# A two-layer streaming encoder: feed-forward with thirds of the frames outermost

## What was changed

The three thirds are now the outermost loop of the feed-forward part. For each third the gate and up tiles of all 22 blocks run, two tiles a block, with the split result kept for all 22 blocks of that third; then each of the eight down products is accumulated over all 22 blocks in PSUM, in three weight pieces of 8, 7 and 7 blocks. Each weight tile is therefore loaded and split three times, once for each third, in four slots in which the raw tile lies where its low part goes. ScalarE takes the down result out of PSUM. The norm steps of a third are placed beside the gate and up tiles of the next one, and those of the mixer beside the first third; at the end of the second layer the finished blocks of earlier thirds are transposed and copied there too.

```diff
-FF_GROUPS = [5, 5, 4, 4, 4]
+NFF = D_FF // 128
+DOWN = (0, 8, 15, NFF)
...
-        FFM = max(FF_GROUPS)
-        ff_hi = at("ff_hi", [128, FFM, T], R1, F32R)
-        ff_lo = at("ff_lo", [128, FFM, T], R1 + FFM * T * 4, F32R)
+        ff_hi = at("ff_hi", [128, NFF, TW], R1, F32R)
+        ff_lo = at("ff_lo", [128, NFF, TW], R1 + NFF * TW * 4, F32R)
+        FS = R1 + 2 * NFF * TW * 4
...
+        spots = ((XE, XE + 4096), (FS, FS + 4096), (XE + 8192, XE + 16384), (XE + 12288, XE + 20480))
+        f_hi = [at(f"f_hi{i}", [128, KD, 128], a, F32R) for i, (a, _) in enumerate(spots)]
+        f_lo = [at(f"f_lo{i}", [128, KD, 128], b, F32R) for i, (_, b) in enumerate(spots)]
+        f_raw = [at(f"f_raw{i}", [128, KD, 128], b) for i, (_, b) in enumerate(spots)]
...
+                def put(slot, free, src, cut):
+                    sp.wait_ge(*free)
+                    for a, b in zip(cut, cut[1:]):
+                        sp.dma_start(f_raw[slot][:, a - cut[0]:b - cut[0], :], src[:, a:b, :]).then_inc(fw_loaded[slot], 16)
+
+                def gate_up(tt, m):
+                    for u in range(4):
...
+                        put(u, free, (wg, wu)[u % 2][:, :, c], (0, 3, 6, 8))
...
+                    with sp.Fori(0, 2) as q:
+                        for d in range(12):
+                            i0 = f_first(tt) + 2 * NFF + d
+                            a, b = DOWN[d % 3:d % 3 + 2]
+                            put(d % 4, (fp_done, q * 12 + (204 * layer + i0 + 1)), wd[:, :, bass.ds(q * 512 + 128 * (d // 3), 128)],
+                                (a, a + 3, b - 2, b))
 
...
+            def norm_of_ffn(layer, tq, u):
+
+                if u == 0:
+                    sum_y(3 + 4 * layer, tq)
+                if u == 1:
+                    spread(3 + 4 * layer, tq)
+                if layer == 0:
+                    if u == 7:
+                        sum_strips(4, tq)
+                    if u == 8:
+                        sum_x(4, tq)
+                    if u == 10:
+                        spread(4, tq)
+                elif u in (9, 11, 13):
+                    b = 2 * tq + (u - 9) // 2
+                    if b < 2 + 3 * tq:
+                        token_block(b)
+
             def ffn(layer):
...
+                g0, _, a0 = plan[f"gu{layer}"]
+                for tt in range(NTT):
+                    p = 3 * layer + tt
+
+                    def pair_up(m, tt=tt, p=p):
+                        for u in range(4):
+                            par, up = divmod(u, 2)
+                            w = (f_hi[u], f_lo[u])
+                            if isinstance(m, int) and m == 0:
+                                if tt == 0:
+                                    w = quad_w(g0, u)
+                                    pe.wait_ge(evac_act, a0 + CREDIT - 3 + u)
+                                    pe.wait_ge(lo_done, g0 + u + 1)
+                                else:
+                                    pe.wait_ge(f_y, 8 * p - 3 + u)
+                                if u == 0:
+                                    pe.wait_ge(hl_done, 6 + 12 * layer + 2 * tt + (1 if tt == 0 else 2))
...
-                    with pe.Fori(2 if n == 0 else 0, ff) as f:
-                        for tt in range(NTT):
-                            project(f * 2 + g0, g0 % 2, tt, h_hi, h_lo, KD, tt, (evac_dve, f * 3 + (d0 + CREDIT - 2 + tt)))
-                        for tt in range(NTT):
-                            project(f * 2 + (g0 + 1), (g0 + 1) % 2, tt, h_hi, h_lo, KD, tt, (evac_act, f * 3 + (a0 + CREDIT + 1 + tt)))
...
-                    if n < len(FF_GROUPS) - 1:
-                        with pe.Fori(0, KD // 2) as j:
-                            for par in range(2):
-                                for tt in range(NTT):
-                                    pe.wait_ge(fflo_done, nff - 2 + tt)
-                                    project(j * 2 + (g0 + par), (g0 + par) % 2, tt, ff_hi, ff_lo, ff, tt,
-                                            (evac_dve, j * 6 + (3 * par + d0 + tt + CREDIT - 2)))
-                        continue
-                    for s_ in range(24):
-                        tt, i = divmod(s_, 8)
-                        if i == 0:
-                            pe.wait_ge(fflo_done, nff - 2 + tt)
-                        project(g0 + i, down_w(g0, i), tt, ff_hi, ff_lo, ff, s_ % 3, (evac_dve, d0 + s_ + CREDIT - 2))
-                        norm_steps(3 + 4 * layer, s_ - 7, 2)
...
+                                pe.wait_ge(f_prod if up else f_sil, m * 2 + (NFF * p + par - 1))
+                            if tt or not isinstance(m, int) or m:
+                                pe.wait_ge(fw_lo, m * 4 + (200 * layer + f_first(tt) + u + 1))
+                            for half in range(2):
+                                if tt == 0 and isinstance(m, int) and m == 0 and u == 0 and half:
+                                    pe.wait_ge(hl_done, 6 + 12 * layer + 2)
+                                last = products(w, tt, h_hi, h_lo, range(4 * half, 4 * half + 4), f_bank(u), 0, KD - 1)
+                            last.then_inc(fp_done, 1)
+                            if isinstance(m, int):
+                                if tt == 0:
+                                    norm_of_mixer(layer, 4 * m + u)
+                                else:
+                                    norm_of_ffn(layer, tt - 1, 4 * m + u)
+
+                    for m in range(5):
+                        pair_up(m)
+                    with pe.Fori(5, NFF // 2) as m:
+                        pair_up(m)
+
+                    for j in range(KD):
+                        b_ = f_bank(j)
+                        if j == 0:
+                            pe.wait_ge(f_sil, NFF * p + NFF - 1)
+                        elif j >= 4:
+                            pe.wait_ge(f_y, 8 * p + j - 3)
+                        for t in range(3):
+                            if j == 0:
+                                pe.wait_ge(fflo_done, NFF * p + DOWN[t + 1])
+                            d = 3 * j + t
+                            pe.wait_ge(fw_lo, 200 * layer + f_first(tt) + 2 * NFF + d + 1)
+                            for k in range(DOWN[t], DOWN[t + 1]):
+                                wh, wl = f_hi[d % 4][:, k - DOWN[t]], f_lo[d % 4][:, k - DOWN[t]]
+                                nc.tensor.matmul(psum[:, b_, 0:TW], wh, ff_hi[:, k, :], start=k == 0, stop=False)
+                                nc.tensor.matmul(psum[:, b_, 0:TW], wh, ff_lo[:, k, :], start=False, stop=False)
+                                last = nc.tensor.matmul(psum[:, b_, 0:TW], wl, ff_hi[:, k, :], start=False, stop=k == NFF - 1)
+                            last.then_inc(fp_done, 1)
...
             for v, (tt, i) in enumerate(TRIO):
-                free = None if tt == 0 else (evac_act, a0 + CREDIT + 2 * tt - 1 + (i if i < 2 else 1))
-                project(g0 + i, trio_w(g0, i), tt, h_hi, h_lo, KD, trio_bank(i, tt), free, ready=12 + 2 * tt + 1)
-                late_norm_steps(3, v, 3)
+                if tt == 0:
+                    free = (f_y, (22, 23, 23)[i])
+                else:
+                    free = (evac_act, a0 + CREDIT + 2 * tt - 1 + (i if i < 2 else 1))
+                if v == 3:
+                    pe.wait_ge(f_y, 24)
+                if v < 5:
+                    project(g0 + i, trio_w(g0, i), tt, h_hi, h_lo, KD, trio_bank(i, tt), free)
+                elif v == 5:
+                    project(g0 + i, trio_w(g0, i), tt, h_hi, h_lo, KD, trio_bank(i, tt), free, part=0)
+                    sum_x(4, 2)
+                    project(g0 + i, trio_w(g0, i), tt, h_hi, h_lo, KD, trio_bank(i, tt), free, part=1)
+                    project(g0 + i, trio_w(g0, i), tt, h_hi, h_lo, KD, trio_bank(i, tt), free, part=2)
+                    spread(4, 2)
+                else:
+                    project(g0 + i, trio_w(g0, i), tt, h_hi, h_lo, KD, trio_bank(i, tt), free, ready=17)
+                if v == 0:
+                    sum_y(3, 2)
+                if v == 1:
+                    spread(3, 2)
+                if v == 4:
+                    sum_strips(4, 2)
...
+                def split_f(m, tt, d, kn=KD):
+                    act.wait_ge(fw_loaded[d % 4], m * 48 + 48 * ((200 * layer + f_first(tt) + d) // 4 + 1))
+                    A(f_hi[d % 4][:, 0:kn], f_raw[d % 4][:, 0:kn], ACT.Copy).then_inc(fw_hi, 1)
...
+                    def pair_up(m, last, tt=tt):
+                        first = isinstance(m, int) and m == 0
+                        if not first:
+                            high(m - 1, 1)
+                        quads = first and tt == 0
+                        if not quads:
+                            split_f(m, tt, 2)
+                        hook(m, 0)
+                        silu(m, 0)
+                        if not quads:
+                            split_f(m, tt, 3)
+                        hook(m, 1)
+                        high(m, 0)
```

(253 more changed lines are left out.)

481 lines of the change are left out of this document (103 added, 378 removed).

## The program it belongs to

```python
D_MODEL = 1024
D_FF = 2816
...
def swiglu(h, i, W):
    return (jax.nn.silu(h @ W['w_ffn_gate'][i]) * (h @ W['w_ffn_up'][i])) @ W['w_ffn_down'][i]

def trunk(x, c, caches, W):
    ...
    for i in range(DEPTH):
        ...
        x = x + gt1 * rmsnorm(y, g[1])
        h = rmsnorm(x, g[2]) * (1 + sc2) + sh2
        x = x + gt2 * rmsnorm(swiglu(h, i, W), g[3])
```

## Baseline

| | before |
|---|---|
| median time | 2989.1 us (2985.24 to 2990.25, 3 runs) |
| profiled execution, span | 2990.8 us |
| TensorE matmul busy | 2819.8 us (94%) |
| VectorE busy | 1180.8 us (39%) |
| ScalarE busy | 1045.1 us (35%) |
| DMA moved | 201.79 MB, 67 GB/s |
| chain that ended last | TensorE 86%, ScalarE 6%, VectorE 4% |

### Its profile

The page is one execution under the profiler, slowest core; times in us unless marked ns, Lnnn a source line. Parts: engine busy times, 40 slices in busy tenths (PEclk is TensorE's granted clock), DMA queues, the critical chain, the costliest instruction groups (busy, mean ns, idle before and its releaser), DMA issues.

```text
span 2990.8 us, 49753 instructions
## 1 busy us (share of the span) xinstructions
PE 2819.8 (94%) x18410; PEld 2627.9 (88%) x18410; DVE 1180.8 (39%) x2461; ACT 1045.1 (35%) x2091; POOL 64.0 (2%) x114
## 2 busy tenths in 40 slices
PE   6899999998999999999789999998989999999997
PEld 4656999997999999999678787887979999999997
DVE  4365554353322323333634343445442323232325
ACT  5454334344112121213545454555442121211224
POOL 0000000000000000000010000000000000000000
PEclk8999999999999999999889999999999999999998
DMA  8476111310111111111121111112111111111111
GB/s 316 152 279 212 36 39 38 103 36 22 38 54 39 53 35 57 35 56 50 60 81 45 48 50 46 45 46 88 42 29 36 55 38 55 35 56 32 56 46 59
DMA packets 233416, 201.79 MB, mean 67 GB/s; under 512 B 24684, under 2 KB 217940, under 8 KB 226740
## 3 DMA queue, kind: packets, MB, share of 16 engines
q1 hardware_dynamic: 226308, 166.31, 17.8%
q0 software_dynamic: 6960, 33.43, 3.2%
HBM read 181.49 MB, written 23.44 MB: 69 GB/s over the span
## 4 chain that ended last, share of the span: by engine, by line
PE 86%; ACT 6%; DVE 4%; issue 2%; DVEq 1%; ACTq 1%; DMA 1%; SPq 0%; POOL 0%
PE psum L781 24%; PE psum L782 23%; PE psum L783 23%; PE psum L971 3%; PE psum L989 3%; PE psum L959 3%; ACT norm_buf L1434 2%; PE psum L902 1%; DVE norm_buf L1996 1%; ACT h_hi L1436 1%; PE psum L940 1%; PE psum L1088 1%; DVE x L2012 1%; PE psum L791 0%; PE psum L834 0%
## 5 line engine op out<-in xcount | busy, mean ns | idle before, releaser
L781 PE MATMUL psum<-h_hi,w_hi 128*128 128x352 f32 x3120 | 1038.2, 333 | 46.1 <-DVE h_lo L2005 37.8
L782 PE MATMUL psum<-h_lo,w_hi 128*128 128x352 f32 x3120 | 1014.1, 325 | 0.0
L783 PE MATMUL psum<-h_hi,w_lo 128*128 128x352 f32 x3120 | 1013.9, 325 | 0.0
L781 PEld LDWEIGHTS psum<-h_hi,w_hi 128*128 128x128 f32 x3120 | 596.7, 191 | 61.9 <-issue 45.0
L782 PEld LDWEIGHTS psum<-h_lo,w_hi 128*128 128x128 f32 x3120 | 598.6, 192 | 0.0
L783 PEld LDWEIGHTS psum<-h_hi,w_lo 128*128 128x128 f32 x3120 | 596.6, 191 | 0.0
L1925 DVE TENSOR_TENSOR w_lo<-w_raw,w_hi 128x1024 fp32r<-128x1024 f32 x195 | 238.6, 1225 | 582.7 <-ACT w_hi L1377 569.3
L1377 ACT ACTIVATE w_hi<-w_raw 128x1024 fp32r<-128x1024 f32 x194 | 204.2, 1053 | 345.9 <-PE psum L783 342.2
L781 PE MATMUL psum<-ff_hi,w_hi 128*128 128x352 f32 x960 | 311.7, 325 | 0.0
L782 PE MATMUL psum<-ff_lo,w_hi 128*128 128x352 f32 x960 | 311.2, 324 | 0.0
L783 PE MATMUL psum<-ff_hi,w_lo 128*128 128x352 f32 x960 | 311.1, 324 | 0.0
(11 more groups left out here) (370 smaller groups left out, 3261.0 us busy)
## 6 DMA issues: line engine op xcount, KB each, us to landing
ada_m<-in_w_ada SPq DMA_DIRECT2D x20, 2048.0 KB, 7.6
w_raw<-in_w_ffn_gate SPq DMA_DIRECT2D x88, 192.0 KB, 2.6
w_raw<-in_w_ffn_up SPq DMA_DIRECT2D x88, 192.0 KB, 2.7
w_raw<-in_w_ffn_down SPq DMA_DIRECT2D x112, 128.0 KB, 2.2
w_raw<-in_w_in_c SPq DMA_DIRECT2D x48, 192.0 KB, 2.6
x<-x_spill POOLq DMA_DIRECT2D x2, 4224.0 KB, 14.0
ada_s<-in_w_ada SPq DMA_DIRECT2D x4, 2048.0 KB, 24.9
w_raw<-in_w_ffn_down SPq DMA_DIRECT2D x128, 64.0 KB, 1.9
```

The source lines that it names most:

```text
L781: nc.tensor.matmul(out, wh[:, k], hi[:, k, c], start=(k == 0), stop=False)
L782: nc.tensor.matmul(out, wh[:, k], lo[:, k, c], start=False, stop=False)
L783: last = nc.tensor.matmul(out, wl[:, k], hi[:, k, c], start=False, stop=(k == kt - 1))
```

## Forecast, written ahead of the run

The prediction took TensorE to bound the feed-forward stages, with gains only at the edges: 20 + 28 + 12 - 6 = 54 us, giving 2935 us, range 2905 to 2975 us, with chance 0.83 for faster.

## Measured

The kernel now needs 2.5% less time.

The changed kernel takes 2913.5 us (median of 4 runs, 2912.0 to 2919.2) against 2987.7 us for the kernel before on the same chip: a ratio of 0.9748, with a 95% interval of 0.9731 to 0.9765, or 74 us less. The profiled executions are 2911.5 and 2990.8 us long. TensorE's share rises from 94 to 96%, VectorE's from 39 to 47%, ScalarE's from 35 to 44%, and the DMA moves 340.72 MB, 117 GB/s over the span.

The account below looks back on a forecast made before the run.

Parts of the forecast that it names:

- The middle cannot get shorter: Feed-forward stage, 740 to 1391 us: TensorE never pauses, 4073 matmuls in 651 us, and their number stays, so no gain.
- About 20 us back at the two feed-forward starts: Both feed-forward starts: 44 first-third tiles, 3.8 us each, run before the second third's input is needed; some 20 of 22 us.
- 28 of 45 us back at the end of the first layer: 1391 to 1537 us: only the last third's chain stays open, mostly covered by 23 us of next projection; 28 us back.
- 12 of 23 us back at the very end: 2900 to 2991 us: the last third's norm, four transposed blocks and their stores remain; 12 of 23 us back.
- 6 us off for norm steps that make TensorE wait: Norm steps threaded into the running matmuls may make TensorE wait: 6 us taken off the gain.
- The tripled supply of weights holds: Feed-forward weights: 46 becomes about 138 GB/s, loads and splits fit; if not, 0.3 us on 408 tiles costs 122 us.

## Afterwards

### Why the prediction was right, and which terms were too small

The direction, the mechanism and the range held: 2935 us were forecast, with 2905 to 2975 us, and 2913.5 us measured, 74 us less than before where 54 us were forecast. The main cause of the gain is that chains of norm steps left TensorE's path: with thirds outermost they run beside matmuls that don't need their results. With the old order of norm steps and waits at the two feed-forward starts put back alone, the two feed-forward stages grew by 12.5 and 13.5 us and the kernel took 2948.5 us. With the second third's norm for the next layer put back alone, the edge between the layers (from the last feed-forward matmul to the first store of the second layer's keys) grew by 13.7 us and the kernel took 2929.1 us. That is 40 of the 79 us between the profiled executions. With both put back in one kernel these three stages were 36.5 us longer than the change's, so the two losses are nearly separate; the kernel as a whole took 2949.3 us, no longer than with the starts alone, mostly because the second layer's mixer, which no edit touches, was 8 us shorter in it. Why it was shorter is open.

The terms of the forecast, one by one, with what was measured in brackets:

- **The middle cannot get shorter** (right). TensorE was busy throughout in the kernel before, 4073 matmuls in 651 us, and in the kernel after, 4056 in 640 us. 80 of the latter are small ones of norm steps; the 3976 products at 0.160 us fill 636 us.
- **About 20 us back at the two feed-forward starts**, since the first third's tiles run before the other thirds' input is needed (26 us). The cause was right and the size too small: the term was sized from a window that began too late. For the second layer I took 2196 to 2240 us, where 6 us were missing, but the stage had begun at 2161 us, and before 2196 us it had already lost more:

```profile
2160.00:2196.00 36.00, 26.25 (x147) 24.26 (x148) 25.12 (x30) 23.70 (x32) 0.00 (x0) 0.81 0.11 30
```

  The columns are stretch, length, busy us (instructions) of TensorE, its weight loads, VectorE, ScalarE and GpSimd, granted clock, DMA share and GB/s. TensorE did 147 matmuls where 225 fit at 0.160 us: 12 us.
- **28 of 45 us back at the end of the first layer** (38 us). This term was furthest off. Of the 29.3 us gained in the first feed-forward part 12.5 belong to its start; the other 16.8 and the 21.5 us at the edge make 38. Too small was the loss before, 45 us. I had priced all 633 matmuls of that window, 1391 to 1537 us, at 0.160 us, though 124 of them are small ones, nearly all of norm steps; its 509 products alone fill 81 of the 146 us, so 65 us held no product. What would remain was sized well by the forecast's own count: 17 us, where 260 matmuls at 0.160 us leave 15 of the 56.5 us behind the last down matmul; 9.6 us of it are two waits for the last third's input. By products alone, 216 here, 22 us remain. What else ran in the old window, the first two thirds' norm steps, now stands beside gate and up tiles and hardly holds them up: between 690 and 1426 us of the kernel after TensorE's one wait is 1.4 us for the split of a weight, and the 80 small matmuls take some 4 us.
- **12 of 23 us back at the very end** (11.6 us: 7.7 in the second feed-forward part beside its start, 3.9 in the tail). That it fits is in part luck: 5.2 of the 7.7 us are what the kernel before gained there when only its wait at the switch to the last group of down tiles was taken away, and the forecast named no such wait. The tail, behind the last feed-forward matmul, is the last third's chain. Its main steps in the timeline of the kernel after (start, length, what, [idle before]):

```profile
2889.50 0.70 ACT L1894 ACTIVATE y_ffn<-psum,post_gate 128x320 f32<-128x320 f32 x2 [8.66 <-PE psum L1334]
...
2890.57 1.28 ACT L1496 ACT_TABLE_LOAD   x1
...
2893.46 1.65 PE L884 MATMUL psum<-diag,ones 128*128 128x128 f32 x6 [1.46 <-DVE diag L2064]
...
2895.14 1.62 DVE L2072 TENSOR_TENSOR norm_buf<-y_ffn,psum 128x1408 f32<-128x1408 f32 x1 [1.74 <-PE psum L884]
2896.84 1.63 DVE L2088 TENSOR_TENSOR x<-x,norm_buf 128x1408 f32<-128x1408 f32 x1
2898.38 1.61 DVE L2072 TENSOR_TENSOR norm_buf<-y_ffn,psum 128x1408 f32<-128x1408 f32 x1
2900.07 1.63 DVE L2088 TENSOR_TENSOR x<-x,norm_buf 128x1408 f32<-128x1408 f32 x1
...
2901.79 5.89 PE L1344 MATMUL psum<-ident,x 128*128 128x128 f32 x32 [6.69 <-issue]
```

  VectorE's four steps of 1.6 us between 2895.1 and 2901.7 us are the longest piece of it; nothing was left to run beside them.
- **6 us off for norm steps that make TensorE wait** (too cautious). The only such waits of more than 1 us in the running products are one in each start, 2.3 and 2.4 us for a tile that a norm step spreads its factors with (`diag`), and they are in the stage lengths already.
- **The tripled supply of weights holds** (right). With only three blocks of each tile loaded and split in two of the three thirds the kernel took 2918.2 us, no less: 142 GB/s and 60 GB/s go with the same 3049 and 3047 matmuls in 480 us. The Trainium skill, page "DMA: Bandwidth & Descriptors", section "Specifications", puts a core's limit at the memory at about 358 GB/s. The trace doesn't bear that out as a ceiling for this core: the kernel after moved 413 GB/s between 20 and 40 us, and the 142 GB/s of its feed-forward stages are far below either.
- **The wait at the switch to the last group of down tiles** was no term of the forecast. The change does away with it too, and it is worth little: the kernel before without it took 7.5 us less (8.4 us in its two feed-forward stages of the profiled executions).

Of the 79 us, 26 at the starts, 13.7 at the edge and 8.4 at the switch were isolated. 3.4 us lie in stages whose work the change doesn't touch. The remaining 28 us are read from the traces alone: about 13.6 in the first feed-forward part, where the old kernel's last group waited for the first third's norm and ran at a lower clock, 7.8 more at the edge, 2.5 in the second feed-forward part and 3.9 in the tail. No kernel took these away by themselves. VectorE's additions of down products, which the change also drops, were not put back either; in the middle of the stage they cost TensorE nothing, but a share in these 28 us is not excluded.

### What to carry to other kernels

When a loop over pieces of the data is outermost, the dependent chain of one piece can hide beside the next piece's work, and only the last piece's chain stays open. Reloading the weights for each piece showed no cost here, where a tile's load and splits fit into the time of the products ahead of it; thinning the loads shows whether that holds. And size an edge from the first matmul of its stage, since a window that starts later can leave out the worst part, and count the large products alone, since small matmuls of a dependent chain priced like products hide its cost.

### What the runs showed of the hardware

The granted clock followed the waits. In the kernel before, TensorE waited for 3.9 us in the 10.5 us at the switch to the last group of down tiles and did 41 matmuls, and the clock of the next 18.5 us was 0.84 of full speed, with 99 matmuls done in 18.45 busy us. With the wait taken away it was 1.00 there and 108 matmuls ran in 17.15 busy us. At 0.160 us each 116 would fit into that stretch, so the lower clock took 2.7 us of it after the wait was over; the gain without the wait was 9 matmuls, 1.4 us, as TensorE then paused for 1.35 us. The clock's two levels are 2.4 and 1.2 GHz. At the first feed-forward start of the kernel before, from 653 to 656 us, the granted clock was 0.50 and the matmuls of the critical chain came every 0.29 us, against 0.16 us at full clock. The Trainium skill, page "TensorE: Matmul & The Clock Gate", section "What's actually happening", says that the clock is set by how busy TensorE has been recently; this trace agrees, with 0.84 behind the wait and 1.00 without it.

The second mixer, from its first store of keys to the second feed-forward part, is a program that neither the change nor an experiment touches. It took from 607.9 us (in the kernel that loads and splits three blocks of each weight tile in two of the thirds) to 619.0 us (in the one with the starts put back) in the profiled executions. Differences of less than about 10 us between two such kernels are better read from their stages than from their totals.
